# Pass 0 of a fused encoder layer: block 1's gate and lin projections behind block 0's, from the same copy in the weight ring

### Which function is being tuned?

```python
def layer(x, conv_hist, ...):                       # d = 1024; 8 streams of 8192 frames, 32 of 32
    h = rmsnorm(x, g_mix)
    z = h @ w_in + b_in
    a_lin, a_gate, u, v = z[..., :512], z[..., 512:1024], z[..., 1024:1536], z[..., 1536:2048]
    g_a, g_b = sigmoid(z[..., 2048:3072]), sigmoid(z[..., 3072:4096])

    glu = a_lin * sigmoid(a_gate)
    xc = concatenate([conv_hist, glu], axis=1)      # new_conv = xc[:, -30:]
    yc = depthwise_causal(xc, w_dw, b_dw)           # 31 taps
    y_a = silu(layernorm(yc, ln_a_g, ln_a_b)) @ w_a_out + b_a_out

    vn = layernorm(v, ln_v_g, ln_v_b)
    y_b = (u * spatial_gating(vn, w_s, b_s)) @ w_b_out   # 128-frame chunks, causal mask
    x = x + (g_a * y_a + g_b * y_b) @ w_o

    h2 = rmsnorm(x, g_ffn)
    gu = h2 @ w_ffn_in
    x = x + (silu(gu[..., :2816]) * gu[..., 2816:]) @ w_ffn_out
    return x, new_conv, vn                          # then rmsnorm(x, g_final)
```

### What does the change do?

Pass 0 is ordered anew. TensorE runs gate, lin, v and u of block 0 and S, then the diagonal convolution, and then gate and lin of block 1 from the ring copies that block 0 used; these two stages are no longer loaded again in pass 0. Their slots are held until then, so the next loads go to the slots in the order of `TURN`. The rows of block 1 are loaded right behind the landed v weights, into four buffers instead of two, and squared behind the u evictions. The row sums, spatial gating and transposes move between the gb groups, block 1's `make_h` and `glu` move forward on VectorE, and the third diagonal and a fifth row of `gl` get places of their own, so that block 1's h and glu can be written while block 0's convolution is still read.

```diff
-        gl = sb("gl", [128, 4, 544], BF16)
+        gl = sb("gl", [128, 5, 544], BF16)
...
-                3: hT1_b[:, 0:KW * 128].rearrange("p (k m) -> p k m", m=128)}
+                3: RR_b[:, 0:KW * 128].rearrange("p (k m) -> p k m", m=128)}
...
+        rows1 = [xst[:, 0, :], xst[:, 1, :],
+                 yctm[:].rearrange("p a b -> p (a b)").bitcast(F32)[:, 0:1024],
+                 acc[:].rearrange("p a b -> p (a b)")[:, 640:1664]]
...
         for t in range(NIT):
             names = ["ga0", "ga1", "gb0", "gb1"]
             more = t + 1 < NIT
-            names += ["a_gate", "a_lin"] if more else []
+            names += ["a_gate", "a_lin"] if more and t > 0 else []
...
+        TURN = (2, 3, 0, 1, 4)
+
+        def slot(g):
+            return g if g < NSLOT else TURN[g % NSLOT]
+
+        def before(g):
+            return TURN[g % NSLOT] if g < 2 * NSLOT else g - NSLOT
+
+        def in_slot(g):
+            return [h for h in range(g + 1) if slot(h) == slot(g)]
...
             def gate_groups(t, chunks):
-                W = weights(t - 1, "a_gate")
+                W = weights(t - 1 if t > 1 else -1, "a_gate")
...
             W = weights(-1, "v")
             for m, i in tiles(0):
                 v_group(m, i, W)
+            u_groups(0)
             pe.wait_ge(ev_["lin"], cnt("lin", 0, 3))
             for cc in DG:
                 pe.wait_ge(c_dg, cc)
...
-            pe.wait_ge(l_mask, 1)
-            b = take_bank("rowsum", 0, 0)
-            for g in range(4):
-                ins = pe.matmul(ps[:, b, g * 128:(g + 1) * 128], lhsT=ones_f[:],
-                                rhs=wsf[:, g, :], start=True, stop=True)
-            ins.then_inc(pe_["rowsum"], 1)
-            u_groups(0)
+            gate_groups(1, range(4))
+            lin_groups(1)
 
             for t in range(NIT):
                 M = ITERS[t]
...
-                if more:
+                if t == 0:
+                    W = weights(0, "gb0")
+                    for i in range(4):
+                        project("gb", S, i, W, i * 128)
+                    row_sums()
+                    conv_rows(0)
+                    for i in range(4):
+                        project("gb", 0, i, W, i * 128)
+                    W = weights(0, "gb1")
+                    project("gb", 0, 4, W, 0)
+                    spatial(0)
+                    conv_channels(0)
+                    for i in range(5, 8):
+                        project("gb", 0, i, W, (i - 4) * 128)
+                    for i in range(4, 8):
+                        project("gb", S, i, W, (i - 4) * 128)
+                elif more:
                     gb_groups(t, 0)
...
-            x_square(1, 0)
-            x_square(1, 1)
             for m, i in tiles(0):
                 v_norm(m, i)
-            x_square(1, 2)
-            x_square(1, 3)
+            u_rows(0)
+            for i in range(4):
+                x_square(1, i)
             for cc in DG:
                 act.wait_ge(pe_["cv"], cnt("cv", 0, cc))
                 act.activation(out=ycsb[:, cc, 0:TP], in_=psf(bank("cv", 0, cc)), func=AF.Identity,
...
-            u_rows(0)
+            act.wait_ge(ev_["lin"], cnt("lin", S, 3))
+            gate_sigmoids(1, range(4))
...
+                if t == 0:
+                    for c in range(4):
+                        gb_sigmoid(S, c)
+                    gb_sigmoid(0, 0)
+                    gb_sigmoid(0, 1)
+                    conv_norm(0)
+                    for c in range(2, 5):
+                        gb_sigmoid(0, c)
+                    conv_silu(0)
+                    for c in range(5, 8):
+                        gb_sigmoid(0, c)
                     for c in range(4, 8):
-                        gb_sigmoid(M[0], c)
+                        gb_sigmoid(S, c)
+                    u_rows(1)
...
-            dve.wait_ge(c_idb, 1)
-            diagonals(1)
...
-            diagonals(2)
+            dve.wait_ge(c_idb, 1)
+            diagonals(1)
...
-                    diagonals(3)
+                    diagonals(2)
             sample_v()
+            diagonals(3)
+            conv_to(0, 20)
+            dve.wait_ge(d_wsg, 16)
+            for q in range(4):
+                rows = slice(32 * q, 32 * q + 32)
+                dve.tensor_copy(out=wsg[rows, :, rows], in_=wsq[rows]).then_inc(c_wsg, 1)
+            make_h(1)
+            conv_to(0, 50)
+            glu(1)
+            conv_to(0, len(TAPS[0]))
...
+        def load_first_rows(eng):
+            src = xp[TP:2 * TP, :].rearrange("(q i) d -> q i d", i=4)
+            for i in range(4):
+                if i == 2:
+                    eng.wait_ge(s_h, h_value(S, 7))
+                eng.dma_start(out=rows1[i], in_=src[:, i, :]).then_inc(
+                    d_xst[i] if i < 2 else d_rows1[i - 2], 16)
...
+            root1(1)
             for g in range(NSLOT, CAST_LAST + 1):
                 if is_cast(g):
                     cast_in(g)
-                if LOADS[g] == (0, "ga1"):
-                    root1(1)
-                if LOADS[g] == (0, "a_lin"):
-                    pool.wait_ge(pe_["ga"], cnt("ga", S, 7))
+                if LOADS[g] == (0, "gb0"):
+                    pool.wait_ge(d_wst, 16)
+                    pool.affine_select(out=wsf, in_=wsf, pattern=[[0, 4], [1, 128]],
+                                       compare_op=ALU.is_ge, fill=0.0, base=0,
+                                       channel_multiplier=-1).then_inc(l_mask, 1)
+                    pool.wait_ge(c_wsg, 4)
+                    pool.affine_select(out=wsg, in_=wsg, pattern=[[0, 4], [1, 128]],
+                                       compare_op=ALU.is_ge, fill=0.0, base=0,
...
+            s_, v_ = landed(LOAD_NO[-1, "v"])
+            sp.wait_ge(s_, v_)
+            load_first_rows(sp)
+            load_xT(sp, 1)
             sp.dma_start(out=wsf, in_=w_st).then_inc(d_wst, 16)
             sp.dma_start(out=wsq[:], in_=w_sq).then_inc(d_wsg, 16)
-            load_stat(sp, 1, 0)
-            load_stat(sp, 1, 1)
-            for g in range(len(LOADS)):
+            write_back(LOAD_NO[-1, "v"])
+            write_back(LOAD_NO[-1, "u"])
+            spread_roots(sp, 1)
+            write_back(LOAD_NO[-1, "a_gate"])
+            write_back(LOAD_NO[-1, "a_lin"])
+            for g in range(4, len(LOADS)):
                 if not is_cast(g):
                     ring_in(g)
                     if g > 0 and is_wout(g - 1):
                         write_back(g - 1)
                 elif is_wout(g) and is_cast(g + 1):
                     write_back(g)
-                if LOADS[g] == (-1, "v"):
-                    load_xT(sp, 1)
-                if LOADS[g] == (-1, "u"):
-                    load_stat(sp, 1, 2)
-                    load_stat(sp, 1, 3)
-                if LOADS[g] == (0, "ga1"):
-                    spread_roots(sp, 1)
```

More of the change, by code:

```diff
@@ L193, in build_program @@
         xa_b = xa[:].rearrange("p a b -> p (a b)").bitcast(BF16)
-        hT1_b = hT[1][:].rearrange("p a b -> p (a b)")
+        RR_b = RR[:].rearrange("p a b -> p (a b)")
         diag = {1: xa_b[:, 0:KW * 128].rearrange("p (k m) -> p k m", m=128),
                 2: xa_b[:, KW * 128:2 * KW * 128].rearrange("p (k m) -> p k m", m=128),
-                3: hT1_b[:, 0:KW * 128].rearrange("p (k m) -> p k m", m=128)}
+                3: RR_b[:, 0:KW * 128].rearrange("p (k m) -> p k m", m=128)}
         sq0 = ycsb[:].rearrange("p a b -> p (a b)").bitcast(F32).rearrange(
@@ L234, in build_program @@
         d_xst = [sem("d_xst%d" % i) for i in range(2)]
+        d_rows1 = [sem("d_rows1%d" % i) for i in range(2)]
         d_xa = [sem("d_xa%d" % i) for i in range(5)]
@@ L328, in build_program @@
         order += [("v", m, i) for m, i in tiles(0)]
+        order += [("u", m, i) for i in range(4) for m in ITERS[0]]
         order += [("cv", 0, cc) for cc in DG] + [("cv", S, 0)]
-        order += [("rowsum", 0, 0)]
-        order += [("u", m, i) for i in range(4) for m in ITERS[0]]
+        order += [("gate", 1, i) for i in range(4)]
+        order += [("lin", 1, i) for i in range(4)]
         for t in range(NIT):
@@ L335, in build_program @@
             order += [("ga", m, i) for i in range(8) for m in M]
-            if more:
+            if t == 0:
+                order += [("gb", S, i) for i in range(4)]
+                order += [("rowsum", 0, 0)]
+                order += yt_keys(0)
+                order += [("gb", 0, i) for i in range(5)]
+                order += sgu_keys(0)
+                order += sa_keys(0)
+                order += [("gb", 0, i) for i in range(5, 8)]
+                order += [("gb", S, i) for i in range(4, 8)]
+            elif more:
                 order += [("gb", m, i) for i in range(4) for m in M]
@@ L443, in landed @@
         def landed(g):
-            same = [h for h in range(g % NSLOT, g + 1, NSLOT) if is_cast(h) == is_cast(g)]
-            return (d_cast if is_cast(g) else d_ring)[g % NSLOT], 16 * len(same)
```

(113 more changed lines are left out.)

### What did one profiled run look like?

The page is one execution under the profiler, slowest core; times in us unless marked ns, Lnnn a source line. Parts: engine busy times, 40 slices in busy tenths (PEclk is TensorE's granted clock), DMA queues, the critical chain, the costliest instruction groups (busy, mean ns, idle before and its releaser), DMA issues.

```text
span 3397.1 us, 51233 instructions; the slowest of 8 cores (3383.5 to 3397.1 us)
## 1 busy us (share of the span) xinstructions
PE 3302.2 (97%) x16621; PEld 1571.8 (46%) x16950; DVE 2479.1 (73%) x4039; ACT 1017.6 (30%) x1663; POOL 271.0 (8%) x378
## 2 busy tenths in 40 slices
PE   6889999999999999999999999999999999999999
PEld 3445444444444444444444444444444444444444
DVE  6656777677877778777677877767787777877742
ACT  2432332413323142232413333241332314233131
POOL 0001101001010000101001010100101001010200
PEclk9989999999999999999999999999999999999999
DMA  9899897676575766747676675667648576664645
GB/s 208 172 223 187 238 246 165 228 159 237 158 208 199 152 231 154 235 167 181 218 159 228 159 211 199 151 230 166 237 156 203 200 158 235 149 212 149 152 177 118
DMA packets 124770, 646.82 MB, mean 190 GB/s; under 512 B 14432, under 2 KB 15712, under 8 KB 76384
## 3 DMA queue, kind: packets, MB, share of 16 engines
q1 hardware_dynamic: 80880, 486.75, 42.4%
q0 software_dynamic: 43056, 155.73, 25.8%
q10 hardware_dynamic: 576, 1.05, 0.1%
HBM read 708.20 MB, written 59.01 MB: 226 GB/s over the span
## 4 chain that ended last, share of the span: by engine, by line
PE 86%; DMA 5%; issue 3%; DVE 3%; ACT 1%; POOL 1%; SPq 0%; DVEq 0%; ACTq 0%; POOLq 0%
PE ps L533 53%; PE ps L825 18%; PE ps L781 7%; PE ps L759 3%; PE ps L764 3%; DMA xst<-xp 2%; DMA ring<-wscr 1%; DMA ring<-wts 1%; PE ps L672 1%; PE ps L559 1%; ACT hT L890 1%; DVE hT L1171 1%; PE ps L640 1%; DVE st L1153 0%; POOL se L1449 0%
## 5 line engine op out<-in xcount | busy, mean ns | idle before, releaser
L533 PE MATMUL ps<-hT,ring 128*128 128x512 bf16 (+1 forms) x9393 | 1992.3, 370 | 35.5 <-DMA ring<-wscr 12.7
L533 PEld LDWEIGHTS ps<-hT,ring 128*128 128x128 bf16 x9608 | 915.5, 98 | 1080.6 <-issue 33.2
L1078 DVE SCALAR_TENSOR_TENSOR acc<-gl,vcol,acc 128x512 f32<-128x512 bf16 x1769 | 1212.4, 746 | 0.0
L825 PE MATMUL ps<-ring,RR 128*128 128x512 bf16 x2709 | 597.5, 379 | 3.3
L1025 ACT ACTIVATE sgt<-ps 128x512 bf16<-128x512 f32 (+1 forms) x374 | 214.5, 578 | 828.6 <-PE ps L533 800.3
L825 PEld LDWEIGHTS ps<-ring,RR 128*128 128x128 bf16 x2772 | 271.2, 98 | 326.8 <-issue 0.4
L1368 DVE TENSOR_TENSOR RR<-ps,sgt 128x512 bf16<-128x512 f32 (+1 forms) x374 | 248.9, 666 | 193.8 <-PE ps L533 149.0
L836 ACT ACTIVATE RR<-ps,vcol 128x512 bf16<-128x512 f32 (+1 forms) x340 | 222.9, 670 | 243.9 <-PE ps L533 242.4
L1433 POOL DMA_DIRECT2D ring<-wts x126 | 92.1, 732 | 2290.9 <-PE ps L533 1977.4
L781 PE MATMUL ps<-ring,hT 128*128 128x512 bf16 x1024 | 226.4, 379 | 4.0 <-DMA ring<-wts 2.7
L885 ACT ACTIVATE junk<-xa 128x1024 bf16<-128x1024 f32 x61 | 64.3, 1053 | 551.6 <-DVE xa L1394 551.6
(11 more groups left out here) (131 smaller groups left out, 1883.1 us busy)
## 6 DMA issues: line engine op xcount, KB each, us to landing
ring<-wscr SPq DMA_DIRECT2D x338, 1024.0 KB, 5.6
ring<-wts POOLq DMA_DIRECT2D x94, 1024.0 KB, 11.6
xa<-xp SPq DMA_DIRECT2D x64, 512.0 KB, 9.5
xst<-xp SPq DMA_DIRECT2D x60, 512.0 KB, 6.5
xT<-xt SPq DMA_DIRECT2D x15, 2048.0 KB, 12.8
yp<-xa POOLq DMA_DIRECT2D x60, 512.0 KB, 7.1
ring<-wts POOLq DMA_DIRECT2D x32, 768.0 KB, 9.8
wscr<-ring SPq DMA_DIRECT2D x23, 1024.0 KB, 12.0
```

The costliest lines, as they stand in the source:

```text
L533: ins = pe.matmul(psf(b, width(m)), lhsT=W[:, kc, w0:w0 + 128], rhs=h[:, kc, cols(m)], start=(kc == 0), stop=(kc == 7))
L825: ins = pe.matmul(psf(b), lhsT=RR[:, j, tcol(m, i)], rhs=W[:, kk, :], start=(j == 0), stop=(j == NJ - 1))
L1078: dve.scalar_tensor_tensor(out=dst, in0=src, scalar=w, in1=a, op0=ALU.mult, op1=ALU.add).then_inc(sig, 1)
```

### What were the times without the change?

| what | value |
| --- | --- |
| time, median of 2 runs | 3636.27 us (3579.84 and 3692.69) |
| the profiled execution's own time | 3398.62 us |
| its span | 3397.1 us (cores: 3383.5 to 3397.1) |
| granted clock, mean of a core | 0.994 to 0.996 |
| TensorE busy | 3302.2 us, 97% |
| VectorE, ScalarE, GpSimd busy | 73%, 30%, 8% |
| DMA, 0 to 260 us | 52.03 MB; casts 19.77 MB in 49.6% of the engines' time, SyncE's and ScalarE's issues 30.95 MB in 39.8% |

### What did the forecast say?

TensorE, busy 97% of the span, was taken as the bound. Savings of 8.2 + 12.7 + 3 = 24 us, less 3 and 3, gave net 18 us (about 19 at timed pace): 3617 us, range 3545 to 3680.

### Faster or slower?

About level: a run takes 0.45% less time than it did.

The kernel after takes 3384.1 us (median; 3381.2 to 3385.0), the kernel before, timed beside it, 3395.3 to 3404.2 us. The ratio is 0.9955, 95% interval [0.9943, 0.9967], about 15 us.

A forecast was written before the change was run, and what follows sets the result against it.

The forecast's parts named there:

- The level, 3617 us: Whole kernel: predicted time after the change, range 3545 to 3680 us, as the two timed runs of before lie 113 us apart.
- The gain, 18 us: Pass 0, about the first 330 us: net saving in the profiled run, 0.5%, about 19 us at the timed runs' pace.
- the part at the convolution: Between diagonal convolution and block 1's gate: an 8.2 us TensorE wait goes, 3 us are taken back for block 1's h.
- TensorE's wait for the weights of block 1's u goes: At the u copy of the weight ring: 12.7 us of waiting and 3 us of slow matmuls go, as u lands in time.
- Two dropped loads: Weight ring: dropping two 1 MB loads, each about 3.3 us of the queues, and freeing load order lets u land in time.
- The 8.2 us wait behind the convolution goes: Between convolution and u groups: with u ahead and row loads right behind the v weights, TensorE's 8.2 us wait should go.
- The h term: Ahead of block 1's gate: gate could start near 92 us, h comes at 90 to 97 us, so 3 us taken back.
- the count: Pass 0: the prediction's estimate of when block 1's h is there, 90 to 97 us, against 111.49 us before.
- Moving VectorE's build of the first diagonal weights shortens nothing at the start: TensorE's first wait, 21.4 us for first frames loaded and squared: moving the build shortens nothing the loads do not already set.
- 3 us for later waits on weights: Later in pass 0: 3 us taken off the gain, as transfers come 20 us sooner through nearly full queues.
- The way to a slower kernel that was named: Block 1's roots and frames land behind the casts: TensorE waits some 25 us, then 15 us for feed-forward weights, about 3655 us.

### Why was the prediction wrong, though its gain was near?

**The main cause.** The kernel became 15 us faster because GpSimd's root of the convolution's variances was moved from ahead of the cast of the a_out weights to behind the cast of b_out. Before, the cast waited for the root until 135.5 us, its write-back went out at 147.7 us and block 1's u load at 152.9 us; TensorE waited 5.4 to 12.7 us for it, depending on the core, and ran at a lower granted clock behind it. With that one move in the old kernel the wait was gone on all eight cores and five of six runs took 3382.4 to 3385.2 us, the time of the whole change (3384.1 us); the sixth took 3398.8 us, as two cores waited some 10 us for the next weight load. With that one move taken back in the new kernel it took 3404.7 us (ratio to the old one 1.0013), no faster than the old one. The ratio with the one move alone is 0.9971 [0.9956, 0.9987] against 0.9955 [0.9943, 0.9967] with all of the change, so by these values, whose intervals overlap, some 5 us of the 15 may hang on the rest, which gave nothing by itself.

**The level, 3617 us: wrong.** It came from the median of two timed runs, 3636 us, with the argument that timed runs go at another pace than the profiled one. This starting level is the step that put the forecast off: the runs lay 113 us apart and both far above the profiled execution's 3398.6 us, and later runs of the old kernel took 3395 to 3404 us, as the profiled one did. The range, 3545 to 3680 us, therefore lay wholly above the 3384.1 us of the new kernel. The forecast gain of 18 us taken from 3398.6 us would have given 3381 us.

**The gain, 18 us: near, measured about 15 us (11 to 19 by the interval).** Its terms were less right than their sum, and that the sum came near is in part luck: on the slowest core the part at the convolution was forecast to win 5 us and lost 3, while a start 4 us sooner was not in the sum, and the 3 us taken off for later waits on weights did not come:

- *TensorE's wait for the weights of block 1's u goes, 12.7 us, with 3 us of slow matmuls behind it:* right in size. The wait is 0 on all cores and 31 recorded matmuls of u take 7.07 us instead of 9.91 us. The reason given, two dropped loads and a freed load order, was the wrong one: the root was not seen in front of the a_out cast, though GpSimd's 36.7 us wait ahead of it stood in the trace.
- *Two dropped loads:* not what ended the wait, but perhaps not worthless. With their traffic put back the kernel took 0.9974 of the old time instead of 0.9955 (the intervals overlap), and TensorE waited 2.4 to 5.8 us for v's weights on four cores.
- *The 8.2 us wait behind the convolution goes, and 3 us come back ahead of block 1's gate:* wrong, this part gave nothing. On the slowest core 6.0 us of waiting for block 1's h and 5.4 us of waiting for v's evictions came instead, 11.4 us for 8.2. The h term was sized 3 us and measured 3.6 to 6.0 us: TensorE was ready for block 1's gate at 93.5 us, close to the 92 us that were forecast, but VectorE could begin h only at 97.9 us (the count had put it at 90 to 97), which let the gate start at 99.4 us. The trip of the roots had been read as the broadcast's 13 us; it took 13.6 us, and the store ahead of it 6.74 us, against 2.2 us in the old kernel. The evictions were not in the sum at all. Putting u right behind v makes u's groups wait for PSUM banks that v's groups still hold; before, the convolution, some 25 us long, stood between them. With the trip of block 1's roots through HBM taken off the path (a kernel that leaves out block 1's own scale) the gate starts with no wait and the kernel takes 3377.3 us, so this trip still costs the new order some 3 us by the ratios to 7 us by the medians.
- *Moving VectorE's build of the first diagonal weights shortens nothing at the start:* wrong by about 2 us. VectorE built them from 9.50 to 13.79 us and only then began its sums of squares; now the sums begin at 9.74 us. With the build put back first, TensorE's first wait was 20.0 to 21.5 us instead of some 17 to 19 us, and the time about 2 us more by the medians (some 6 us by the ratios, whose intervals overlap).
- *3 us for later waits on weights:* too much. No such wait shows in the first 420 us on the slowest core, and at most 0.9 us on any other.

**The way to a slower kernel that was named**, block 1's roots and frames landing behind the casts, with 25 us of waiting ahead of its gate and 15 us more in the feed-forward stage, happened at a quarter of its first size (6.0 us), and not in the second part.

The Trainium skill ("TensorE: Matmul & The Clock Gate", section "What's actually happening") names two levels of TensorE's clock, 1.2 and 2.4 GHz. The trace agrees: behind the 12.73 us of idle time that ended with u's weights in the kernel before, the granted clock was 0.50 from 189 to 195 us and 1.00 from 197 us on, and the first 20 matmuls took 366 ns each in the mean, against 226 ns in v's groups at a granted clock of 1.00.

### What carries over to other kernels?

When a DMA load comes late, follow its issuing engine's queue back to the instruction that held it, on every engine in the chain, before crediting bytes or buffers: here a 1.4 us computation that waited 36.7 us for its input stood ahead of a cast in program order, and cost more than two 1 MB loads (some 12 us in the old kernel and 20 us in the new one, against 0 to 8 us). When a long stage is taken from between two short ones, ask what it was hiding, here PSUM evictions. And look at all cores: where six gain, another wait can sit on the other two, and the slowest one is the time.

### What was not expected of the hardware?

The same load comes at different times on the eight cores of one execution: before, the wait for u ran from 5.4 us (core 3) to 12.7 us (core 6), and with the root alone moved six cores finished at 3375.6 to 3379.4 us while two waited some 10 us for v and finished at 3393.8 and 3397.2 us. A small transfer is not a quick one beside others: in the kernel after, the 2 KB of roots took 6.74 us to reach HBM (DMA share 0.45 from 76 to 84 us), against 2.2 us in the kernel before (0.23 from 94 to 98 us), and their 256 KB broadcast took 13.58 us to come back (0.99 from 84 to 98 us), against 13.3 us (0.85 from 98 to 111 us). Whether the cores' loads collide in HBM or only in their own queues was not tried.
